# Half a projection tile ahead of the next logits, half behind the transposes, in nine units of an attention stage

### What is the reference?

```python
s = jnp.einsum("bqmhd,bkmhd->bmhqk", q, k) * (HEAD_DIM ** -0.5)
p = jax.nn.softmax(s, axis=-1)
a = (p[:, 0] - lam * p[:, 1]).astype(v.dtype)
return jnp.einsum("bhqk,bkhd->bqhd", a, v)
...
o = rmsnorm(o, subln) * (1.0 - lam_init)
return o.reshape(bsz, -1, DIFF_V_WIDTH).astype(h_lat.dtype) @ w_o
...
h = h + g1 * y
```

### What does the change do?

PE: the tile of units 23 to 30 is cut in two. Heads 0 and 1 of tile j (six matmuls) now stand at the start of unit u = 23 + j, ahead of the next unit's logits, and the wait for the addition of the tile before (`wo_res`) stands in front of them. Heads 2 and 3 (six matmuls) stand behind the unit's transposes. In unit 23 the second half thereby comes behind the transposes too. ACT and DVE: the late order begins with unit 23 instead of 24, and DVE leaves out the addition in unit 23, where no tile has been done.

```diff
@@ PE @@
                     if j == 0:
                         tile_taken(pe, 31)
-                        out_tile(0, 0, range(4), 0)
+                    if j < 8:
+                        wait(pe, wo_res, j)
+                        out_tile(j, 0, range(2), 0)
                     if u < UNITS_D - 1:
                         diff_logits(u + 1)
                     diff_turn(u)
-                    if 0 < j < 8:
-                        pe.wait_ge(wo_res, j)
-                        out_tile(j, 0, range(4), 0)
+                    if j < 8:
+                        out_tile(j, 0, range(2, 4), 0)
                     elif j == 8:
@@ ACT @@
-                late = u >= UNITS_D - 8
+                late = u >= UNITS_D - 9
@@ DVE @@
-                if u >= UNITS_D - 8:
-                    if u == UNITS_D - 8:
+                if u >= UNITS_D - 9:
+                    if u == UNITS_D - 9:
                         maxima(u)
-                    if t - len(TILES) <= 8:
+                    if 1 <= t - len(TILES) <= 8:
                         out_residual(t - len(TILES) - 1, 0, 0)
```

### What does the profiler show before the change?

The page is one execution under the profiler, slowest core; times in us unless marked ns, Lnnn a source line. Parts: engine busy times, 40 slices in busy tenths (PEclk is TensorE's granted clock), DMA queues, the critical chain, the costliest instruction groups (busy, mean ns, idle before and its releaser), DMA issues.

```text
span 1739.3 us, 22898 instructions
## 1 busy us (share of the span) xinstructions
PE 1672.8 (96%) x8888; PEld 1393.1 (80%) x8888; DVE 975.8 (56%) x1805; ACT 677.8 (39%) x1413; POOL 61.9 (4%) x120
## 2 busy tenths in 40 slices
PE   4999999999999999999999999999999899999999
PEld 2777777777999999777888888887888788888887
DVE  4667466766777766767555554436555533333332
ACT  3334555564455555554322222223222433333221
POOL 0000000000000000000000000000000000000000
PEclk9899998999999999998999999998999999999999
DMA  8886333313223131222666665442443233333332
GB/s 309 210 244 180 99 96 98 97 25 87 54 55 104 38 110 37 86 73 56 189 179 182 192 178 153 116 122 75 130 124 97 73 97 97 97 97 97 100 113 79
DMA packets 290215, 202.02 MB, mean 116 GB/s; under 512 B 76247, under 2 KB 272072, under 8 KB 289082
## 3 DMA queue, kind: packets, MB, share of 16 engines
q1 hardware_dynamic: 266942, 133.21, 27.5%
q0 software_dynamic: 15536, 56.37, 10.7%
q10 hardware_dynamic: 7628, 10.97, 1.9%
HBM read 197.33 MB, written 5.28 MB: 116 GB/s over the span
## 4 chain that ended last, share of the span: by engine, by line
PE 88%; DVE 6%; ACT 2%; issue 2%; DMA 2%; ACTq 1%; SPq 0%; DVEq 0%
PE PS L864 13%; PE PS L866 13%; PE PS L865 13%; PE PS L848 4%; PE PS L846 4%; PE PS L847 4%; PE PS L1285 3%; PE PS L1287 3%; PE PS L1286 3%; PE PS L1335 2%; PE PS L1094 2%; PE PS L1359 2%; PE PS L1068 2%; PE PS L1347 1%; PE PS L1076 1%
## 5 line engine op out<-in xcount | busy, mean ns | idle before, releaser
L2016 DVE TENSOR_TENSOR WL<-WS,WH 128x512 fp32r<-128x512 f32 x416 | 268.0, 686 | 256.2 <-ACT WH L1508 255.7
L1508 ACT ACTIVATE WH<-WS 128x512 fp32r<-128x512 f32 x416 | 237.7, 621 | 179.1 <-PE PS L848 130.7
L864 PE MATMUL PS<-A3H,WL 128*128 128x512 f32 x672 | 262.9, 391 | 0.1
L866 PE MATMUL PS<-A3H,WH 128*128 128x512 f32 x672 | 261.7, 389 | 0.0
L865 PE MATMUL PS<-A3L,WH 128*128 128x512 f32 x672 | 261.4, 389 | 0.0
L864 PEld LDWEIGHTS PS<-A3H,WL 128*128 128x128 f32 x672 | 126.1, 188 | 30.0 <-issue 4.4
L866 PEld LDWEIGHTS PS<-A3H,WH 128*128 128x128 f32 x672 | 126.1, 188 | 26.4
L865 PEld LDWEIGHTS PS<-A3L,WH 128*128 128x128 f32 x672 | 126.2, 188 | 26.0
L846 PE MATMUL PS<-GH,WL 128*128 128x512 f32 x352 | 137.4, 390 | 0.6 <-DVE WL L2016 0.6
L848 PE MATMUL PS<-GH,WH 128*128 128x512 f32 x352 | 137.0, 389 | 0.0
L847 PE MATMUL PS<-GL,WH 128*128 128x512 f32 x352 | 137.0, 389 | 0.0
(11 more groups left out here) (363 smaller groups left out, 3429.1 us busy)
## 6 DMA issues: line engine op xcount, KB each, us to landing
AW<-in_ada_w POOLq DMA_DIRECT2D x96, 512.0 KB, 4.1
WS<-in_ffn_w_gate_up SPq DMA_DIRECT2D x88, 512.0 KB, 4.6
WS<-in_ffn_w_down SPq DMA_DIRECT2D x32, 512.0 KB, 4.2
WS<-in_sc_w_in SPq DMA_DIRECT2D x24, 512.0 KB, 4.1
AB<-in_w_ada SPq DMA_DIRECT2D x8, 1024.0 KB, 15.7
WS<-in_w_in SPq DMA_DIRECT2D x32, 256.0 KB, 4.4
WS<-in_diff_w_qkv SPq DMA_DIRECT2D x64, 128.0 KB, 2.6
WS<-in_ffn_w_down SPq DMA_DIRECT2D x16, 384.0 KB, 3.5
```

What stands on the lines that cost most here:

```text
L864: mm(PS[:, b, :], wl[:, k, :], hi[:, k, 0:S], start=(k == 0), stop=False)
L866: m = mm(PS[:, b, :], wh[:, k, :], hi[:, k, 0:S], start=False, stop=(k == KT - 1))
L1508: f(weights(p)[0][:, k, :], WS[:, p % 2, k, :], ACT.Copy).then_inc(w_hi, 1)
L2016: tt(lo[:, k, :], WS[:, p % 2, k, :], hi[:, k, :].bitcast(F32), ALU.subtract).then_inc(w_lo, 1)
```

### What were the times without the change?

| | us |
|---|---|
| three runs | 1736.89, 1743.03, 1743.45 |
| median | 1743.03 |
| the profiled execution's span | 1739.3 |
| PE busy in it | 1672.8 (96%) |
| DVE busy | 975.8 (56%) |
| ACT busy | 677.8 (39%) |
| the last nine units, first tile to last transposes | 710.2 to 769.6 |

### What did the forecast say?

PE, busy for 96% of the span, was taken as the bound, with 6.06 us of waits in the last nine units; the units' shifts summed to +0.75, say +0.8, on 1743.03: 1743.8 us, range 1737.0 to 1748.0.

### Faster or slower?

The edit hardly moved the run time (+0.17%).

The changed kernel takes 1744.95 us (median of 21 runs, 1736.98 to 1748.35) beside 1741.33 for the kernel before (21 runs, 1736.89 to 1743.45). The ratio is 1.0017, with an interval of 1.0010 to 1.0024: about 3.0 us slower, between 1.7 and 4.2 (the two medians lie 3.6 apart). That is within 0.5%, and inside the predicted range of 1737.0 to 1748.0; that range is 11 us wide and takes in the time before as well, so the time alone says little about the mechanism. The profiled execution has a span of 1741.5 us, PE busy for 1676.9 of it (96%).

A forecast was written before the change was run, and what follows sets the result against it.

The forecast's parts named there:

- Half tiles: Units 23 to 30 on PE: a half takes 1.49 us, each cut costs 0.08, eight cuts 0.7.
- the sum of gaps: PE's idle gaps in the last nine units: 6.9 us after, as many as before, with 0.7 for the cuts.
- the place to which the sum was added: The +0.8 us was added to the median of 1743.03, not to the profiled span of 1739.3.
- Rival (a): Clock falls in a new PE gap: 3.0 us at half clock costs 1.5, giving 1745.3, or 1746.8 with both; chance 0.33.
- a single gap of 1.98: PE idle before 336.06 us, with the clock at 0.50 from 337 to 340; cited for rival (a).
- (b): PE's new waits for DVE's additions and scaling don't come: -2.3 us, 1740.7; chance 0.12.
- (c): The change fills all PE's gaps in the last nine units: -6.2 us, 1736.8; chance 0.05.

The follow-up runs named there:

- The seam alone: Kernel before with PE's order and whole tiles kept; only ACT's and DVE's late order begins with unit 23: ratio 0.9998 (0.9985 to 1.0011).
- three edits of the order on ACT and DVE: Kernel before, whole tiles, with late order from unit 23, O's copy behind exponentials, unit 31's mixing ahead of adding tile 7: 1737.32 us, 0.9972.

### Why was the prediction right, and where it was not?

**Right: the mechanism, by its rows.** The gaps were named one by one, and each is there. By starts, predicted and measured: ahead of unit 24's logits 2.05 and 2.05; O 0.58 twice, and 0.60 and 0.61; behind unit 26 0.97 and 0.85; ahead of tiles 1 and 5 0.24 twice, and 0.24 twice; ahead of tiles 3 and 7 0.25 twice, and 0.13 and 0.14; the last transposes 1.76 and 1.79. Their sum came out at 6.65 where I had 6.9, by a weighing of 1.43 as there. No wait for exponentials is left in units 24 and 28.

**Off: the step "Half tiles", and with it the sum.** I took a half as 1.49 us wherever it stands. Ahead of the logits it is 1.60 (741.29 to 742.89): 0.33 from its last matmul to the logits instead of 0.235, and 0.33 instead of 0.32 for its first step. That is 0.11 more in each of the seven units where PE goes on from such a half without a wait, 0.8 in all. I had priced the cut as one more first step, 0.08. Partly against it, in units 25, 26 and 29 the addition came 0.12 earlier than I had it, because a head split holds DVE for 0.60 (739.88 to 740.48) and not the 0.73 that I put in. That 0.73, from 739.16 to 739.89, held a wait that the trace of the kernel before doesn't mark: there the addition started 0.05 behind the end of the tile's last matmul (739.45 + 0.39).

```profile
739.45 0.39 PE L1375 MATMUL PS<-CAH,WH 128*128 128x512 f32 x1
```

So units 23, 24, 27 and 28 each came out 0.09 to 0.13 longer than worked out, the others right to 0.03: some +0.45, which makes +1.20 instead of +0.75.

**Right for a wrong reason: the sum of gaps.** I measured the waits for the addition against a weighing of 1.43, which is what it takes in front of logits. In front of a half tile it takes 1.26. Against that the additions cost 2.67 us, where I had 1.95 (and 1.60 came, by 1.43), and the cut costs nothing. The time of release was right, the time at which PE would have been there was not; in the sum these cancel, but not in the question of what to mend: it is the addition, not the cut. Nor had I priced the seam by itself, which costs 0.28 here.

**Luck: the place to which the sum was added.** I added to 1743.03, a median of three runs; of 21 it is 1741.33. With that the forecast would have been 1742.1, and the measured time lies 2.8 above. Of this 0.45 is the step above; about 1 is the half clock of 1.05 +- 0.99, and the remainder I put down to the scatter of medians, which no run isolates. That the point of 1743.8 lay only 1.2 under the measured 1744.95 was luck: a base that was 1.7 too high stood against an effect that was put too low.

**Rival (a), the clock, was partly true.** The clock falls in the gap that I named, though not in every execution (one profile of five), and the price, 1.33 us, is near the 1.5 that I had put down. It explains at most a part of the 1.05 +- 0.99 us of half clock. By far the most half clock lies in places that the change doesn't touch: of the first 430 us some 17 to 24 us are lost to it, differing from profile to profile of one kernel (23.9, 17.1 and 23.9 in the three of the changed one, 22.1 and 20.5 in the two of the kernel before, each the sum over short windows of the window's length times one less the clock). The seam alone, without halves, has 23.9 as well. What the change has to do with that stays open. My comparison with a single gap of 1.98 was too little to judge by, as the gaps of 1.08 and 1.89 that went either way show.

**Rivals (b) and (c) fell.** The new waits came, all seven, and the gaps were not filled.

### What carries over to other kernels?

Moving half of a block of work ahead of a wait also moves it closer to the end of the block before it, whose result lies in the same bank: look first who has to be done with the bank before the next piece may start, and move that step along (here 2.5 us). Before work is moved to fill an engine's gaps, read the queue of the engine that it waits for: a copy that stood ahead of the exponentials and itself waited for PE was worth 2.6 us, and three edits of the order on ACT and DVE won 3.9 us where this change lost 1.2 (both at full clock). A start that follows another engine's end by 0.05 us, time after time, is to be read as a wait even where the trace marks none: four of the seven here were of that kind.

### What did the runs show of the hardware that was not expected?

- The time from one operation to the next on PE depends on what follows: the twelve matmuls of a weighing take 1.43 us until logits start and 1.26 until an fp32r tile starts, and a tile's last matmul takes 0.32 to 0.33 until logits and 0.235 until another of its own or a weighing.
- Behind one and the same gap of 1.89 us the clock was at 0.50 in one profile and at 1.00 in four; behind another of 1.08 us it was at 0.50 in five profiles and at 1.00 in eight.
- Runs of one kernel differ by up to 11 us, as between 1736.98 and 1748.35; the granted clock was 0.982 in the one and 0.976 in the other, and by span times clock they differ by 0.7. Span times granted clock settles differences of 0.4 to 0.8 us that the spans alone leave open to 1 or 2.
